# Softmax denominators of layer 0's latent attention: from a reciprocal on VectorE to logarithm and exponential on ScalarE

## The edit

VectorE's reciprocal in `normalize` goes. ScalarE gets a function `denominator` that writes the same buffer as exp(-ln(x)), with two activations and a semaphore wait between them. It calls it right after the exponential of units 4, 16, 28 and 40 of the heads 1 to 7 (28 calls), and four times behind the last unit. VectorE waits for it before its multiplication. The arithmetic differs only in how the reciprocal is formed.

```diff
@@ def normalize, VectorE
                 if p >= 0:
                     eng.wait_ge(nrm.sem, nrm.at(*NRM[p]))
-                eng.reciprocal(out=rden[v, 0:n], in_=raw[qb][o, 0:n]).then_inc(rec.sem, rec.up(h, qb))
                 eng.wait_ge(rec.sem, rec.at(h, qb))
                 t = mul(attn[v, h // 2, own(qb)], raw[qb][v, 0:n], rden[v, 0:n])
                 t.then_inc(nrm.sem, nrm.up(h, qb))
@@ ScalarE
+            def denominator(h, qb):
+                v, o, n = slice(64 * (h % 2), 64 * (h % 2) + 64), slice(64 - 64 * (h % 2), 128 - 64 * (h % 2)), NB[qb]
+                eng.wait_ge(raw_ev.sem, raw_ev.at(h, qb))
+                p = NRM_AT[(h, qb)] - 1
+                if p >= 0:
+                    eng.wait_ge(nrm.sem, nrm.at(*NRM[p]))
+                act(rden[v, 0:n], raw[qb][o, 0:n], AF.Ln).then_inc(d_ln.sem, d_ln.up("l0", h, qb))
+                eng.wait_ge(d_ln.sem, d_ln.at("l0", h, qb))
+                act(rden[v, 0:n], rden[v, 0:n], AF.Exp, scale=-1.0).then_inc(rec.sem, rec.up(h, qb))
+
             for g in range(8 * UNITS):
                 b = s_bank(g)
                 eng.wait_ge(s_mm.sem, s_mm.at(g))
...
                 act(out, src, AF.Exp, scale=SC0).then_inc(s_exp.sem, s_exp.up(g))
+                if unit(g)[0] and unit(g)[1] in NRM_UNIT:
+                    denominator(unit(g)[0] - 1, NRM_UNIT[unit(g)[1]])
+            for qb in (0, 1, 2, 3):
+                denominator(7, qb)
             norm_sq("m0.0")
```

## The program it belongs to

```python
def one_block(qblk):
    s = jnp.einsum('bqhd,bkhd->bhqk', qblk, k, preferred_element_type=jnp.float32) * scale
    p = jax.nn.softmax(s, axis=-1).astype(v.dtype)
    return jnp.einsum('bhqk,bkhd->bqhd', p, v)
...
attn = blocked_attention(q, k, v, MLA_QK ** -0.5).reshape(B, S, MLA_HEADS * MLA_V)
return jnp.concatenate([pool_mixer(a_in, w_pool, pool_scale), attn], axis=-1) @ w_out
```

## The kernel as it stood

| | |
|---|---|
| median of 3 runs | 2263.67 us |
| profiled execution, its own time | 2264.69 us |
| span of its slowest core | 2263.1 us (other cores 2252.8 to 2262.6) |
| PE, matmuls | 1955.0 us, 86% of the span |
| DVE | 1300.3 us, 57% |
| ACT | 1074.3 us, 47% |
| DVE RECIPROCAL, layer 0 | 32 times, 103.9 us, mean 3246 ns |
| ACT exponentials of layer 0's attention (PT) | 440 times, 422.2 us, mean 988 ns |
| chain of waits that ended last | PE 74%, DVE 8%, issue 7%, ACT 6% |

### One profiled run, no edit

One profiled execution on the slowest core, in us unless ns is written; L12 is line 12 of the kernel. 1 busy time (PEld: TensorE's weight loads), 2 busy tenths in 40 slices (PEclk: granted clock), 3 DMA queues, 4 the chain that ended last, 5 costly groups with the idle time before them and its releaser, 6 DMA issues.

```text
span 2263.1 us, 32064 instructions; the slowest of 8 cores (2252.8 to 2263.1 us)
## 1 busy us (share of the span) xinstructions
PE 1955.0 (86%) x9628; PEld 870.6 (38%) x9628; DVE 1300.3 (57%) x1859; ACT 1074.3 (47%) x1434; POOL 396.9 (18%) x358
## 2 busy tenths in 40 slices
PE   1788866899999997889999997588999888999998
PEld 0233432243434333334444443344444323444443
DVE  0334355555545544556666668557777755565656
ACT  3244335688888894341111113468878853212120
POOL 2302203242433301430000002201100005100000
PEclk9988687999999998999999999789999969999999
DMA  9541103175657442032222224414314160433233
GB/s 183 110 70 24 26 15 79 44 131 100 126 96 121 85 145 35 3 56 38 38 38 38 38 38 121 76 33 62 66 43 75 29 158 0 56 56 58 38 56 112
DMA packets 108322, 153.61 MB, mean 68 GB/s; under 512 B 14208, under 2 KB 70464, under 8 KB 106624
## 3 DMA queue, kind: packets, MB, share of 16 engines
q0 software_dynamic: 72224, 82.38, 25.5%
q1 hardware_dynamic: 35936, 69.19, 10.5%
HBM read 216.58 MB, written 17.33 MB: 103 GB/s over the span
## 4 chain that ended last, share of the span: by engine, by line
PE 74%; DVE 8%; issue 7%; ACT 6%; DMA 3%; POOL 1%; another core or an unknown queue 1%; DVEq 0%; ACTq 0%; POOLq 0%
PE psum L677 73%; DMA x_b<-xall 2%; DVE x L1302 2%; DVE tmp_m L1302 1%; ACT E L1751 1%; ACT h_mlp L1752 1%; ACT sstat L1751 1%; DMA w<-w_mlp 1%; DVE rot L1302 1%; DVE KT L1302 1%; DVE PL L1305 1%; DVE KTL L1302 1%; ACT sq_m L1751 1%; DVE w L1507 1%
## 5 line engine op out<-in xcount | busy, mean ns | idle before, releaser
L677 PE MATMUL psum<-h_mlp,w 128*128 128x512 bf16 (+1 forms) x2240 | 503.5, 380 | 16.2 <-ACT relu L1751 12.4
L1751 ACT ACTIVATE PT<-psum 128x1024 bf16<-128x1024 f32 (+1 forms) x440 | 422.2, 988 | 87.6 <-PE psum L677 81.2
L677 PE MATMUL psum<-act,w 128*128 128x512 bf16 (+1 forms) x1792 | 387.5, 378 | 12.9 <-DVE xT L1302 12.9
L1751 ACT ACTIVATE relu<-psum 128x512 f32<-128x512 f32 (+1 forms) x224 | 131.9, 590 | 529.2 <-PE psum L677 518.5
L677 PEld LDWEIGHTS psum<-h_mlp,w 128*128 128x128 bf16 x2240 | 219.5, 99 | 273.2 <-issue 32.3
L1305 DVE TENSOR_TENSOR act<-relu 128x512 bf16<-128x512 f32 (+1 forms) x224 | 152.9, 684 | 232.1 <-ACT relu L1751 232.1
L677 PE MATMUL psum<-QT,KT 96*128 96x512 bf16 (+2 forms) x896 | 256.6, 369 | 25.8 <-issue 14.8
L677 PEld LDWEIGHTS psum<-act,w 128*128 128x128 bf16 x1792 | 176.2, 98 | 221.6 <-issue 19.8
L677 PE MATMUL psum<-PT,Vh 128*128 128x512 bf16 (+2 forms) x896 | 256.9, 369 | 0.6 <-ACT PT L1751 0.6
L1302 DVE SCALAR_TENSOR_TENSOR xT<-psum,mods,xT 128x512 f32<-128x512 f32 (+1 forms) x288 | 208.7, 733 | 49.4 <-PE psum L677 27.1
L1302 DVE SCALAR_TENSOR_TENSOR x<-psum,mods,x 128x512 f32<-128x512 f32 x216 | 160.1, 750 | 37.6 <-PE psum L677 18.2
(11 more groups left out here) (181 smaller groups left out, 2187.5 us busy)
## 6 DMA issues: line engine op xcount, KB each, us to landing
w<-w_mlp POOLq DMA_DIRECT2D x32, 1024.0 KB, 14.0
w<-w_ada POOLq DMA_DIRECT2D x24, 1024.0 KB, 11.1
x_b<-xall POOLq DMA_DIRECT2D x9, 1024.0 KB, 16.0
T<-rbt SPq DMA_DIRECT2D x16, 512.0 KB, 4.2
RA<-scr_k SPq DMA_DIRECT2D x40, 192.0 KB, 4.2
xT<-xall SPq DMA_DIRECT2D x3, 2048.0 KB, 15.2
x<-scr_x SPq DMA_DIRECT2D x3, 2048.0 KB, 29.9
RB<-scr_k SPq DMA_DIRECT2D x40, 128.0 KB, 4.5
```

The source lines that it names most:

```text
L677: return eng.matmul(out, lhsT=lhsT, rhs=rhs, start=start, stop=stop)
L1751: return eng.activation(out=out, in_=in_, func=func, scale=scale)
```

## Measured

The edit cost 0.7% of the run time.

The changed kernel took 2278.12 us (median of seven executions; before 2263.67 us), a ratio of 1.007 with a 95% interval of 1.0048 to 1.0092. It is 0.7% slower.

What follows compares the result with a forecast made beforehand. The prediction took ScalarE, nearly level with TensorE, to bound the loop and VectorE to be the path at its end. 24 us for 19 pairs, less 2.5 and 6, gave about +16 us: 2280 us, range 2265 to 2292.

Steps and rivals of the forecast that it cites:

- ScalarE and TensorE are nearly level in the loop: Layer 0's attention, 480 to 850 us: ScalarE's exponentials took 223.8 us with 47.7 us idle before them, nearly all ended by TensorE.
- ScalarE a little ahead as the limit: In layer 0's attention loop ScalarE was taken to bound slightly more than TensorE, with little room for more work.
- VectorE's relief is worth nothing there: Inside the attention loop VectorE is not the limit, so taking reciprocals of about 3.35 us off it gains nothing.
- Nine pairs hide: Heads 1, 3 and 5, units 16, 28 and 40: pairs fit ScalarE's 1.56 us idle time, costing nearly nothing.
- The price of an exposed pair: Other 19 pairs in the loop: 1.25 us each, 24 us together, before 2 or 3 us off for gaps.
- The term for the small gaps: In the loop, small idle gaps of ScalarE take 2 or 3 us off the 19 pairs' cost; 2.5 in the sum.
- The gain at the end: Behind the loop VectorE is the path; pairs shorter than reciprocals by 2.0 us give back 6 us in all.
- the first wait: Behind the loop, TensorE's 5.84 us wait for the first normalized block shrinks by 2 us.
- the second: Behind the loop, TensorE's later 3.09 us wait, from residual additions queued behind all four reciprocals, goes.
- The term for the clock: Output projection: low-clock matmuls after the 3.09 us wait (four in 1.86 us) run faster, about 1 us gained.
- 24 - 2.5 - 6: Whole kernel: 19 pairs' cost less small gaps less the end's gain, about +16 us, 0.7% slower.

## Looking back

### Why the prediction was right, and which of its terms were off

**The main cause.** The kernel became 14.5 us slower because 19 of the 28 pairs of logarithm and exponential inside layer 0's attention loop met a ScalarE with no idle time long enough to hold them. They cost 19.2 us: the stretch between the first and the last exponential grew from 505.9 to 525.1 us. Behind the loop the pairs gave back 8.2 us. A kernel with the pairs in the loop alone (2282.39 us) had the loop's growth, 19.3 us, without the gain; one with them behind the loop alone had a loop of 505.8 us and 7.9 us of the gain. Another 4 us came from layer 1, and their cause stays open (see below).

**ScalarE and TensorE are nearly level in the loop: right; ScalarE a little ahead as the limit: the waits do not show it.** TensorE may compute scores only two units ahead, so a delay of one exponential soon reaches it. With the pairs its idle time before the scores rose from 25.8 to 43.0 us on the page, of which ScalarE ended 22.8 us. But from 480 to 850 us on core 0 of the kernel before, TensorE waited only 4.2 us for exponentials, and the exponentials 44.8 us for TensorE; in the changed kernel it was 19.3 and 31.3 us. The pairs made ScalarE the limit in places where it had not been.

**VectorE's relief is worth nothing there: right.** With the 28 reciprocals computed by VectorE in addition, the loop took 524.8 us against 525.1 us.

**Nine pairs hide: right, to 0.02 us each.** The nine stand in heads 1, 3 and 5, right behind a task that fills the shared bank with keys. The forecast took one idle stretch of 1.56 us, where TensorE waits for VectorE to empty the shared bank, and counted the places with the same order of tasks. Moved two units behind those places, the same nine pairs cost 1.19 us each, and the kernel took 2291.97 us. So it is the place that makes them free, not the lighter VectorE. A kernel with these nine and the four pairs behind the loop had a loop of 506.1 us and took 0.9974 of the time before. Its gain is that of the end, 7.9 us there; the nine cost nothing and give nothing.

**The price of an exposed pair: too high.** The forecast took 1.25 us for each of 19 and 2.5 us off for all gaps together, 21.5 us. A pair did occupy ScalarE for 1.26 us (from 591.72 to 592.98 us in the timeline), but the 19 cost 1.01 us on the mean, from 0.75 to 1.43 us by place, 19.25 us in all. The term for the small gaps was too low. ScalarE's idle time before the exponentials fell by 14.7 us (median over the cores), 11.0 us of it behind the nine free pairs, so that the small waits for TensorE elsewhere gave up 3.7 us, about 0.2 us for each of the 19. VectorE's relief gave nothing: with the 28 reciprocals computed in addition the 19 cost the same. Which wait took how much of which pair was not taken apart.

**The price of two activations.** Each of the pair's two activations of 512 elements took 627 ns, 0.1 us stood between them, and the next exponential began 0.09 us before the pair's end. The Trainium skill, page "ScalarE: Activation LUTs", section "What ACT_TABLE_LOAD costs", gives 186 ns + 0.833 ns for each element of an activation without pointer operands, and about 93 ns of overlap between two in a row. By that an activation of 512 elements would be an estimated 613 ns. The trace agrees within 14 ns, and with the overlap. The changed kernel has two table loads, at 2.9 and 43.6 us on its slowest core, as many as the kernel before, and none in the loop. The same page, section "Table sets: the hidden batching unit", says that one set holds both logarithm and exponential. The trace agrees.

**The gain at the end: right in kind, too low.** The forecast was 6 us: 2 for the first wait, 3.1 for the second, 1 for the clock. Measured were 8.2 us. By medians over the cores, the time from the last exponential to the first matmul of the output projection fell by 1.7 us (7.7 to 6.0), the step from its 32nd to its 33rd matmul by 3.8 us (4.0 to 0.2; 3.5 us before on core 0, up to 5.0 on others), and the rest of the projection by 3.0 us (64.7 to 61.7), while its first 32 matmuls took 0.2 us more. The term for the clock, 1 us in the forecast and 3.0 us here, is the one that was mis-sized. On core 0 before, about seven matmuls after the 3.09 us wait started 0.43 us apart instead of 0.22, which explains about 1.5 us; after the two longest later pauses, in front of the 161st and the 225th matmul, there were 14 and 9 such matmuls before and 8 and 7 after the change.

**What the sum left out.** 19.2 - 8.2 is 11.0 us, and 14.5 were measured. From the end of the projection to the end of the kernel, where the program is the same, the median core took 1307.9 us instead of 1303.9. The difference lies in layer 1's attention, and TensorE's granted clock differs there. The first 34.4 us of that stage (from its first projection matmul to the first of its output projection), on core 0 and on core 2 of the changed kernel (stretch, its length, busy time of PE, PEld, DVE, ACT and POOL with the number of instructions, PEclk, DMA share, GB/s):

```profile
1448.40:1482.80 34.40, 24.50 (x141) 14.81 (x141) 13.87 (x25) 8.65 (x15) 4.29 (x7) 0.91 0.30 66
```

```profile
1448.60:1483.00 34.40, 25.08 (x118) 14.66 (x121) 12.71 (x23) 7.40 (x12) 4.24 (x7) 0.70 0.31 66
```

Core 2 got 0.70 of the full clock where core 0 got 0.91, and took 418 us for the stage against 412. Core 2 and four others took 414 to 418 us, while before all but one took 411 to 412 us. It was partly luck that the forecast's 24 - 2.5 - 6 came so near: two errors of about 2 us each (the pair's price, the end) take the forecast's 16 us to 11, and these 4 us, which it did not have, brought the result back. They were not chance in one execution: the median core's span was 2270.8 to 2279.9 us in the seven executions of the changed kernel and 2256.6 to 2261.9 us in nineteen of the kernel before, and the medians of these, 2273.2 and 2257.9, lie 15.3 us apart, again 4 us more than 11.0. But why more cores take the slower course stays open, as by a shift of the time at which they arrive: no run was made for it, only one execution of each kernel can be looked into, and the stretch behind the projection lay between 1303.4 and 1307.2 us in the traces of the other kernels. Nor is it shown that the lower clock is the whole of the 6 us.

### What to carry to other kernels

When work moves to an engine that is level with the bottleneck, don't price it by the engine's mean idle share: look at which idle stretch follows each place, compare its length with the work, and count the places by the order of the tasks. Here the same 1.26 us cost 0.00 or 1.2 us depending on a shift of two units. Price the stretch behind the loop separately: there the engine that frees its results is the path. Here the chain of four blocks became 7.5 us shorter (18.4 to 10.9 us on core 0), and the stretch 8.2 us.

### What the hardware showed that was not expected

- TensorE's clock fell after a short stop. Before the 3.09 us wait in the output projection (core 0 of the kernel before) its matmuls started 0.22 us apart, behind it about seven 0.43 us apart, the step from 2.4 to 1.2 GHz. The granted clock, third figure from the end in these rows from before and behind the wait, shows it:

```profile
886.00:888.30 2.30, 2.30 (x12) 0.88 (x9) 2.11 (x2) 0.00 (x0) 0.00 (x0) 1.00 0.00 0
891.40:893.20 1.80, 1.72 (x5) 0.64 (x6) 1.80 (x3) 0.00 (x0) 1.41 (x2) 0.50 0.24 19
```

A stop of 3.1 us cost about 1.5 us more than itself. The Trainium skill, page "TensorE: Matmul & The Clock Gate", section "HAM oscillation — how this bites in real kernels", describes this course: a wait for data, and then matmuls at half the clock. The trace agrees, though the wait here was for VectorE to free a PSUM bank.
- The reciprocal on VectorE took 3.35 us for 64 partitions of 512 float32 elements, 6.5 ns for each of the 512, while logarithm and exponential together took 1.26 us on ScalarE.
